# Spatial products inside the first gate step, and the squares of v summed by VectorE

### What is the reference?

```python
def gmlp_mixer(u, v, g_v, w_s, b_s):
    vn = rmsnorm(v, g_v)                       # sum of squares over the width, then rsqrt
    ...
    s = jnp.einsum('hts,bnshc->bnthc', ws, vr) + b_s[:, :lc].T[None, None, :, :, None]
    return u * s.reshape(B, L, GMLP_WIDTH), vn
...
    mod = (c @ w_ada + b_ada)[:, None, :]      # modulation, six parts
    y_c, v_rows = gmlp_mixer(u, v, g_v, w_s, b_s)
    branches = jnp.einsum('blnw,nwd->blnd', jnp.stack([y_a, y_b, y_c], axis=2), w_br)
    gate = jax.nn.sigmoid(gates.reshape(gates.shape[0], gates.shape[1], N_BRANCH, D_MODEL))
    merged = jnp.sum(gate * branches, axis=2)
```

### What was edited?

The sum of v's squares leaves PE's eight accumulating matmuls: VectorE adds the eight square tiles, and PE makes one matmul with ones after tile s = 2. The root on ScalarE and the norm on VectorE move from s = 1 to s = 2. The first gate step is written out ahead of the loop. In it, PE does spatial products 0 to 3 after the first gate tile and 4 to 7 after the second, with banks 4, 5, 3 and 7; modulation chunk 0 comes after the first four, chunk 1 after the third gate tile, chunk 2 before the first branch half and chunk 3 after it. VectorE gates two spatial results ahead of each of its splits 4 to 7. The load of the first modulation chunk no longer waits for the spatial products.

```diff
@@ -132,6 +132,7 @@
         FIRST_STEPS = ((0, 0), (0, 1), (1, 0), (1, 1), (0, 2), (0, 3), (1, 2), (1, 3))
         PAIR_STEPS = tuple((e, c) for e in range(2) for c in range(4))
         GATHER_BANKS = (6, 7, 4, 5)
+        SPATIAL_BANKS = (4, 5, 3, 7)
         BY_GPSIMD = (0, 2, 4, 7, 9)
         MERGED_PARTS = ((0, 4), (4, 8), (8, 12), (12, 15), (15, 16))
 
@@ -269,6 +270,7 @@
             sem(n) for n in ("exp_in", "mk_ready", "rounds_ready", "oh_ready", "gc_ready", "xg_d", "hid_ready",
                              "ylo_ready", "acc_ready", "round_ready", "y_ready"))
         ya4_ready = sem("ya4_ready")
+        vsum_ready = sem("vsum_ready")
         wcol_done, wcol_ready, y_done = (sem(n) for n in ("wcol_done", "wcol_ready", "y_done"))
         shift_sums, shifts_spread, shift_logits = (sem(n) for n in ("shift_sums", "shifts_spread", "shift_logits"))
         u_ready, u15_ready, u15s_ready, seq_done, seq_ready = (
@@ -385,8 +387,8 @@
             for n in range(3):
                 gate_load(0, n, 2 * (MIX_TILES - MIX_RING + n) + 2)
             br_load(0)
+            ada_load(0, 0)
             sp.wait_ge(mix_mm, WT)
-            ada_load(0, 0)
             ada_load(0, 1)
             with sp.Fori(0, KT - 1) as ot:
                 ada_load(ot, 2)
@@ -732,7 +734,7 @@
                         act.wait_ge(pst_stored[k], 16 * WT // 2)
                     act.wait_ge(conv_stored, 16)
                     act.activation(vsq[:], proj[:, 4 * WT:5 * WT, :], ACT.Square).then_inc(sq_ready, 1)
-                if s == 1:
+                if s == 2:
                     root(2)
                 if s >= 3:
                     save_vtok(2 * (s - 3))
@@ -950,7 +952,9 @@
                 for k in (2 * s + 3, 2 * s + 4):
                     split_lo(mix_then_gates(MIX_IT - 1, k))
                 if s == 1:
-
+                    dve.wait_ge(sq_ready, SQ_BEFORE)
+                    dve.tensor_reduce(v_t[:], vsq[:].rearrange("p f t -> p t f"), AX_X, ALU.add).then_inc(vsum_ready, 1)
+                if s == 2:
                     dve.wait_ge(sums_done, 2)
                     rsqrt(bank[7][:, 0:T], W, 2)
                     for f in range(WT):
@@ -963,9 +967,9 @@
                     dve.wait_ge(vtr_done, u + 1)
                     dve.tensor_copy(vtok[0:n, u // 2, 512:1024], bank[7][0:n, :]).then_inc(vtok_d, 1)
 
-            for h in range(WT):
+            def spatial(h):
                 dve.wait_ge(mix_mm, h + 1)
-                b = bank[4 + h % 4]
+                b = bank[SPATIAL_BANKS[h % 4]]
                 u = proj[:, 5 * WT + h, :]
                 tt(b[:, 0:TP].rearrange("p (n t) -> p n t", n=2), b[:, 0:TP].rearrange("p (n t) -> p n t", n=2),
                    bs[:, h, :].unsqueeze(1).broadcast_to([P, 2, P]), ALU.add)
@@ -979,9 +983,12 @@
                 tt(ml[:, f0:f1, :], merged[:, f0:f1, :], mh[:, f0:f1, :].bitcast(F32), ALU.subtract).then_inc(ml_ready, 1)
 
 
-            def gates_step(ot, unit):
+            def gates_step(ot, unit, first=False):
                 split_lo(unit(ot, 3))
                 for k in range(4, 10):
+                    if first and k < 8:
+                        spatial(2 * k - 8)
+                        spatial(2 * k - 7)
                     if k == 9 and unit is gates_then_wo:
                         for part_ in range(len(MERGED_PARTS) - 1):
                             merged_rests(part_)
@@ -1002,8 +1009,10 @@
                 chain.link(tt(gt[:, 0, :], bank[5][:, 0:T], sig[:, 2, :], ALU.mult))
                 tt(dst, dst, gt[:, 0, :], ALU.add).then_inc(merged_ready, 1)
 
-            with dve.Fori(0, KT - 1) as ot:
+            gates_step(0, gate_unit, True)
+            with dve.Fori(1, KT - 1) as ot:
                 chain.loop(ot, 3)
+                chain.at -= 3
                 gates_step(ot, gate_unit)
             chain.end(KT - 1)
             gates_step(KT - 1, gates_then_wo)
@@ -1401,20 +1410,22 @@
                         last.then_inc(pool_mm, 1)
                 if s == 1:
                     pe.wait_ge(yb_ready, WT)
-                    sums(vsq, WT, 7, WT)
+                if s == 2:
+                    pe.wait_ge(vsum_ready, 1)
+                    mm(bank[7][:, 0:T], ones[:], v_t[:], start=True, stop=True).then_inc(sums_done, 1)
                 if s == 3:
                     pe.wait_ge(vn_ready, WT)
                 if s >= 3:
                     vtr(2 * (s - 3))
                     vtr(2 * (s - 3) + 1)
 
-            pe.wait_ge(vtok_a, 3)
-            pe.wait_ge(vtok_d, 3)
-            for h in range(WT):
-                b = bank[4 + h % 4]
+            def spatial(h):
+                b = bank[SPATIAL_BANKS[h % 4]]
                 if h >= 4:
                     pe.wait_ge(yc_ready, h - 3)
-                elif h < 2:
+                elif h == 0:
+                    pe.wait_ge(vtok_a, 3)
+                    pe.wait_ge(vtok_d, 3)
                     pe.wait_ge(tile_saved, MIX_RING + MIX_TILES)
                 for c in range(2):
                     mm(b[:, P * c:P * c + P], vtok[:, c, P * h:P * h + P], wst[:, h, :], start=True, stop=True)
@@ -1427,24 +1438,46 @@
                           (ysp[:, 4 * WT:5 * WT, :], ysp[:, 5 * WT:6 * WT, :])][n]
                 half(gate_unit(ot, 6 + n), 3 + n, hi, lo, 0, True, True)
 
+            def modulation(ot, j):
+                ada_chunk(adaw[j % 2], j, ada_loaded[j % 2], ot * 32 + (16 if j < 2 else 32))
+
+            def first_step():
+                pe.wait_ge(tile_saved, MIX_RING + MIX_TILES - 3)
+                pe.wait_ge(part_ready, ADA1_BLOCKS + 1)
+                for n in range(3):
+                    pe.wait_ge(sig_ready, n + 1)
+                    tile(gate_unit, 0, 2 * n, n, hh, hl)
+                    for h in range(4 * n, 4 * n + 4) if n < 2 else ():
+                        spatial(h)
+                    if n != 1:
+                        modulation(0, n // 2)
+                pe.wait_ge(yc_ready, WT)
+                modulation(0, 2)
+                pe.wait_ge(merged_ready, 1)
+                branch(0, 0)
+                modulation(0, 3)
+                branch(0, 1)
+                ada_select(ADA1_BLOCKS)
+                branch(0, 2)
+
             def gates_step(ot):
                 for n in range(3):
                     pe.wait_ge(sig_ready, ot * 3 + (n + 1))
                     tile(gate_unit, ot, 2 * n, n, hh, hl)
                     if n == 0:
                         pe.wait_ge(part_ready, ot + ADA1_BLOCKS + 1)
-                        for j in range(2):
-                            ada_chunk(adaw[j], j, ada_loaded[j], ot * 32 + 16)
-                for j in range(2, 4):
-                    ada_chunk(adaw[j % 2], j, ada_loaded[j % 2], ot * 32 + 32)
+                        modulation(ot, 0)
+                        modulation(ot, 1)
+                modulation(ot, 2)
+                modulation(ot, 3)
                 pe.wait_ge(merged_ready, ot + 1)
                 for n in range(3):
                     branch(ot, n)
                     if n == 1:
                         ada_select(ot + ADA1_BLOCKS)
 
-            pe.wait_ge(yc_ready, WT)
-            with pe.Fori(0, KT) as ot:
+            first_step()
+            with pe.Fori(1, KT) as ot:
                 gates_step(ot)
 
             for q in range(4):
```

### Where does the old version spend its time?

How to read it: one execution, slowest core, us unless ns; L and a number is a source line. 1 busy time by engine, 2 the same in 40 slices (tenths; PEclk the granted TensorE clock), 3 DMA queues, 4 the chain that set the end, 5 groups by cost and what they waited for, 6 DMA issues and landing times.

```text
span 1587.4 us, 26574 instructions
## 1 busy us (share of the span) xinstructions
PE 1519.0 (96%) x10373; PEld 1181.0 (74%) x10373; DVE 583.1 (37%) x979; ACT 473.0 (30%) x598; POOL 251.0 (16%) x421
## 2 busy tenths in 40 slices
PE   5889999999999999999999999999999999999995
PEld 2569999999898998998998999996445445445443
DVE  2323444434433343333443336544122222222225
ACT  2223333334244344343344434322101101101103
POOL 0005998701400000000000002443000000000002
PEclk9899999999999999999999999999999999999997
DMA  9997455542376765776756777427999999999991
GB/s 376 414 397 253 166 168 176 175 159 83 120 290 268 284 255 225 275 288 262 290 232 235 289 282 300 169 87 307 395 421 421 420 422 421 421 422 421 423 419 74
DMA packets 65535, 456.71 MB, mean 288 GB/s; under 512 B 7712, under 2 KB 8096, under 8 KB 12624
## 3 DMA queue, kind: packets, MB, share of 16 engines
q1 hardware_dynamic: 64768, 454.66, 72.1%
q0 software_dynamic: 720, 1.41, 0.3%
HBM read 452.93 MB, written 3.12 MB: 287 GB/s over the span
## 4 chain that ended last, share of the span: by engine, by line
PE 84%; DMA 11%; DVE 3%; issue 1%; ACT 1%; SPq 0%; POOL 0%; DVEq 0%; ACTq 0%; PEldq 0%
PE bank L1358 18%; PE bank L1360 17%; PE bank L1359 17%; PE bank L1591 10%; PE bank L1630 5%; DMA dring<-in_w_down 5%; PE bank L1304 5%; DMA ada<-in_w_ada 4%; DMA ring<-in_w_up 3%; PE bank L1558 2%; PE bank L1313 1%; PE bank L1572 1%; PE bank L1573 1%; PE bank L1295 1%; PE bank L1609 1%
## 5 line engine op out<-in xcount | busy, mean ns | idle before, releaser
L875 DVE TENSOR_TENSOR wl<-mixw,wh 128x1024 fp32r<-128x1024 f32 x212 | 272.3, 1286 | 434.3 <-ACT wh L666 429.6
L1358 PE MATMUL bank<-hh,wh 128*128 128x288 f32 x1440 | 428.5, 298 | 1.4 <-DVE proj L875 1.4
L1359 PE MATMUL bank<-hl,wh 128*128 128x288 f32 x1440 | 424.8, 295 | 0.0
L1360 PE MATMUL bank<-hh,wl 128*128 128x288 f32 x1440 | 423.4, 294 | 0.0
L666 ACT ACTIVATE wh<-mixw 128x1024 fp32r<-128x1024 f32 x212 | 224.4, 1059 | 324.3 <-PE bank L1360 318.1
L1358 PEld LDWEIGHTS bank<-hh,wh 128*128 128x128 f32 x1440 | 269.8, 187 | 15.0 <-issue 14.9
L1360 PEld LDWEIGHTS bank<-hh,wl 128*128 128x128 f32 x1440 | 271.2, 188 | 0.0
L1359 PEld LDWEIGHTS bank<-hl,wh 128*128 128x128 f32 x1440 | 270.3, 188 | 0.1
L1591 PE MATMUL bank<-ring,xg 128*64 128x512 f32 x512 | 232.0, 597 | 4.9 <-DMA ring<-in_w_up 3.0
L1593 PE MATMUL bank<-ring,xg 128*64 128x512 f32 x512 | 232.3, 598 | 0.0
L1591 PEld LDWEIGHTS bank<-ring,xg 128*64 128x64 f32 x512 | 65.3, 136 | 123.5 <-issue 120.2
(11 more groups left out here) (275 smaller groups left out, 2057.9 us busy)
## 6 DMA issues: line engine op xcount, KB each, us to landing
adaw<-in_w_ada SPq DMA_DIRECT2D x64, 1024.0 KB, 5.8
ring<-in_w_gate SPq DMA_DIRECT2D x64, 1024.0 KB, 17.2
ring<-in_w_up SPq DMA_DIRECT2D x64, 1024.0 KB, 19.2
dring<-in_w_down SPq DMA_DIRECT2D x64, 1024.0 KB, 17.7
mixw<-in_w_gt SPq DMA_DIRECT2D x48, 1024.0 KB, 8.3
mixw<-in_w_mix SPq DMA_DIRECT2D x42, 1024.0 KB, 4.9
ada<-in_w_ada SPq DMA_DIRECT2D x32, 1024.0 KB, 16.0
brw<-in_w_br SPq DMA_DIRECT2D x16, 1536.0 KB, 9.4
```

What stands on the lines that cost most here:

```text
L875: return dve.tensor_tensor(out, a, b, op)
L1358: mm(out, wh[:, s, k, :], hi[:, first + k, :], start=start and k == 0, stop=False)
L1359: mm(out, wh[:, s, k, :], lo[:, first + k, :], start=False, stop=False)
L1360: last = mm(out, wl[:, s, k, :], hi[:, first + k, :], start=False, stop=stop and k == HALF - 1)
```

### How long did it take before?

| what | us |
|---|---|
| median of 3 runs (lowest, highest) | 1595.71 (1591.3, 1599.13) |
| the profiled execution's own time | 1589.17 |
| its span in the profile | 1587.4 |
| PE busy | 1519.0 (96%) |
| VectorE (DVE) busy | 583.1 (37%) |
| ScalarE (ACT) busy | 473.0 (30%) |
| GpSimd (POOL) busy | 251.0 (16%) |
| one later gate step (464.90 to 498.60) | 33.7 |

### What happened to the run time?

Run time stayed within half a per cent, down by 0.23%.

| what | before | after |
|---|---|---|
| median of 20 runs each (lowest, highest), us | 1593.68 (1587.56, 1599.13) | 1590.51 (1587.67, 1592.39) |
| the profiled execution's own time / its span, us | 1589.17 / 1587.4 | 1590.73 / 1589.0 |
| PE busy in the profile, us | 1519.0 | 1514.8 |
| VectorE busy, us | 583.1 | 582.7 |

The ratio of the times is 0.9977, with a 95% interval of 0.9968 to 0.9987: the change takes 3.6 us off at the mean and 3.2 at the median. Yet the two profiled executions stand the other way round, the changed kernel's being 1.6 us longer. The spread says why. Ten of the 20 runs of the kernel before lie at 1587.6 to 1592.0 us and ten at 1595.4 to 1599.1 us, with nothing between; all 20 runs of the changed kernel lie in the lower range. The profile of before was taken in its lower group. The gain cannot be read without that.

The account below looks back on a forecast made before the run. The prediction took PE, 96% busy and leading the chain of waits, as the bound. Terms +0.7 (norm), -2.9 (gaps) and +1.4 (late chunk) gave about -0.8 us of 1595.7: 1595 us, range 1589 to 1600, 0.90 within 0.5%.

Parts of the forecast that it names:

- The sum of squares leaves PE, 3.3 us earlier, but the norm comes after the split behind the third tile, and PE waits 4 us: 0.7 us lost.: Before the turn of v: it could start near 392.1, but the norm ends near 396.0; loses about 0.7 us.
- The reduction is cheap.: VectorE's strided sum costs its elements' share; otherwise several times that, with late loads, some 3 us each, about 1601.
- Two gaps of 1.48 and 1.39 us go, 2.9 us, and the products' 7.8 us stay.: PE's idle before the spatial products and first gate matmul goes, gain 2.9 us; the products stay inside the step.
- A modulation chunk comes late, 1 to 2 us.: First gate step: the fourth chunk loads only once the second is used, so PE waits some 1 to 2 us more.
- The sum, -0.8 us.: Whole change: +0.7 - 2.9 + 1.4 = about -0.8 us of 1595.7, far within the 0.5% that is 8 us.

Follow-up runs that it names:

- spatial half alone: Changed kernel with sum of v's squares and its norm put back as before, only the spatial products moved: 1587.6 us median of 9 runs, ratio to before 0.9959.
- norm half: Run alone: kernel before with only v's sum of squares, root and norm moved, spatial products left between projection and gates; 1594.3 us median of 12 runs, ratio 1.0001.

### Why was the prediction right in its range and wrong in the source of the gain?

The forecast was 1595 us, no change beyond 0.5%, from a sum of -0.8 us. Measured: 1590.51 against 1593.68 us at the median of 20 runs each, ratio 0.9977 (0.9968 to 0.9987), 3.6 us less. The range held it, the size of the gain did not match: 0.8 us was forecast. That the time fell inside is owed to a range 11 us wide and not to the sum, which left out the main cause. The forecast also took its base, 1595.7 us, from three runs between 1591.3 and 1599.1 us, and its terms from an execution of 1589.17 us; that spread was there to be seen.

**The main cause of the measured gain** is a fall of PE's clock that the kernel before has in about half of its executions, and that the changed order does not have. Between the projection and the first gate step PE used to idle 1.5 us, do eight light spatial products and idle 1.4 us. In one profile of the kernel before (1589.17 us) the products start 0.97 us apart at a granted clock of 1.00, 2.4 GHz; in another of the same program (1596.78 us) the clock goes to 0.50, 1.2 GHz, in the second product and is back at 1.00 only in the first gate tile, the products are 1.71 us apart from the third on, and the stretch from the last turn of v to the second gate step takes 59.7 us instead of 52.9. With the same kernel's gaps filled by twelve small matmuls both profiles kept the clock at 1.00, and none of 24 runs was above 1596.29 us though the kernel's end took 3.3 us longer. The times of the measured comparison fit: 20 runs of before form two groups of ten with means of 1590.9 and 1596.6 us, 5.7 us apart where the two traces of the stretch differ by 6.8, and 20 of the changed kernel all lie under 1592.4. Only one execution of the upper group was profiled; that the others hold the same fall is inferred from the times. Half of 5.7 is 2.9 us of the 3.6. The rest, 0.8 us, is what the changed kernel (mean 1590.1) has on before's lower group. It is not clear of the spread of these runs (a standard deviation of 1.4 us in the lower group), and no trace shows it.

The Trainium skill, TensorE: Matmul & The Clock Gate, Part 1 (What's actually happening), says that the array runs at one of two rates by how busy it has been, and its section on HAM oscillation tells of a kernel whose waits put it back to the lower one over and over. Both levels and a fall behind a wait are what these traces show; that the same program falls in one execution and not in the next is shown by the traces here.

Step by step:

- *The sum of squares leaves PE, 3.3 us earlier, but the norm comes after the split behind the third tile, and PE waits 4 us: 0.7 us lost.* Right. The norm began at 388.25 us where 388.0 was forecast, PE resumed at 396.26 where 396.0 was. With this half alone the last turn of v came 0.7 us later in the trace, and the time was 1.0001 times that before (0.9989 to 1.0014). The wait was 3.0 us, not 4, as PE itself got there later: 0.6 us waiting for the reduction, and the small matmul. Missed was what a 3 us wait may do next. In the changed kernel's profile the clock fell to 0.51 behind it, and the loss became 2.3 us.
- *The reduction is cheap.* The forecast took it at its elements' share; it took 4.37 us for 2,304 elements, 1.9 ns for each, where a split takes 1.2. It did not matter, as VectorE had the time: the norm started 0.25 us late.
- *Two gaps of 1.48 and 1.39 us go, 2.9 us, and the products' 7.8 us stay.* Here the prediction failed. It priced the gaps at their length in one profile, in which the clock stood at 1.00. It read that clock as a property of the kernel, where it was one of two outcomes. With the spatial half alone the kernel took 1587.6 us, 0.9959 times before (0.9944 to 0.9973), that is 6.5 us, and its trace showed 1.7 us against the good profile of before and 8.4 us against the other. Against the runs of before outside the upper group it gained 3.4 us, of which the traces leave 1.7 unexplained.
- *A modulation chunk comes late, 1 to 2 us.* Right in place and smaller than forecast: 0.7 us in the changed kernel and 1.0 us with the spatial half alone.
- *The sum, -0.8 us.* From the first profile of before to that of the changed kernel the stretch came out 0.5 us longer: 2.3 us lost where 0.7 was forecast, 1.8 us gained where 1.5 was. That the changed kernel's mean lies 0.8 us under that of before's lower group is the number of the sum by luck. The sum knows nothing of the upper group, which is where most of the gain lies.

The change would probably be better without its norm half: the spatial half alone had 1587.6 us at the median, the whole change 1590.51 (in different series, ratios to before 0.9959 and 0.9977, whose intervals overlap at the edge: 0.9944 to 0.9973 and 0.9968 to 0.9987). The trace has 2.1 us for that difference, 0.7 for the norm and 1.6 for the clock behind its wait, less 0.2 in the rest.

The Trainium skill, VectorE: DVE Perf Modes, section on the perf-mode tier table, puts the reduction at the lowest rate, at which it gives 2,293 ns for 2,048 elements of an fp32 addition of two tensors; by that an estimate for this one is 2.6 us. The trace has 4.37 us for a reduction whose elements lie 288 apart, and the trace decides.

### What carries over to other kernels?

Read a spread before reading a profile: if the runs of one program lie in two groups, one profile tells only of the group that it fell in, and a second profile of the unchanged kernel is the cheapest experiment. Here a 1.5 us gap of PE followed by light work cost its length in one execution and 6.8 us more in the next. Such a gap can be worth more than its row says, and light PE work was better put between full tiles, where no profile shows a fall. When work leaves PE for an engine that must first finish an ordered piece, follow that engine's order to the next hand-over, since the wait comes there.

### What did the runs show of the hardware that was not expected?

- The same program, with the same 1.5 us gap, kept a granted clock of 1.00 in one execution and had 0.50 from about 417.8 to 434.9 us in another, which cost 6.8 us. What decides it is not shown.
- PE idle for 2.99 us was followed by a fall to half the clock in one kernel's profile and by none in that of another; where it fell, it was back 4.4 us after PE had resumed (396.2 to 400.6), under back-to-back matmuls.
- The busy share does not show the low clock: among the products PE was busy 6.00 us of 6.00 at 0.50, and 3.68 of 3.69 at 1.00. The spacing of like instructions (1.71 us against 0.97) or the granted clock shows it.
- Twelve small matmuls more, between 414 and 426 us, went with a second unexplained wait of 2.2 and 2.1 us near the kernel's end (1565 and 1563 us), in both profiles of that kernel. The cause is open.
